# Neighbourhood attention bias: from a VectorE addition on the scores to a matmul that accumulates into them

## The diff under test

The queries and the attention's output keep their order: the reversed views of the two evictions are gone. The bias addition on VectorE is gone too. Instead, after the two score matmuls of a latent block, two more matmuls multiply a constant reversing matrix (`C_FLIP`, 128x128) with the bias tile's 256 columns and accumulate into the same two banks; TensorE waits for the masked bias there.

```diff
@@ attention, TensorE @@
+                    local = kind == "na" and s == 0
                     for a in range(2):
                         i = mm(PS[:, a, 0:nk], q[64 * a:64 * a + 64, h, s * T + qt * 128:s * T + (qt + 1) * 128],
-                               k[64 * a:64 * a + 64, h, k0:k0 + nk], True, True)
+                               k[64 * a:64 * a + 64, h, k0:k0 + nk], True, not local)
+                    if local:
+                        pe.wait_ge(*bias_masked.at(l, 1))
+                        for a in range(2):
+                            i = mm(PS[:, a, 0:T], cst[:, C_FLIP:C_FLIP + 128],
+                                   nab[:, 2 * h + a, (2 - 2 * qt) * 64:(2 - 2 * qt) * 64 + T], False, True)
                     i.then_inc(scores.sem, 1)
@@ eviction of the projections, ScalarE (VectorE alike) @@
-                    elif u["name"] == "nq":
-                        nc.scalar.activation(tiles_turned(o), query_tiles(bank[:, 0:w]), ACT.Copy, scale=0.125)\
-                            .then_inc(w_act.sem, 1)
-                    elif u["name"] == "dq":
+                    elif u["name"] in ("dq", "nq"):
                         nc.scalar.activation(o, bank[:, 0:w], ACT.Copy, scale=0.125).then_inc(w_act.sem, 1)
@@ eviction of the attention's output, ScalarE @@
-                                nc.scalar.activation(dst, src[:, :, ::-1],
-                                                     ACT.Copy).then_inc(at_act.sem, 1)
+                                nc.scalar.activation(dst, src, ACT.Copy).then_inc(at_act.sem, 1)
@@ attention, VectorE @@
-                        if kind == "na" and s == 0:
-                            dve.wait_ge(*bias_masked.at(l, 1))
-                            near = (2 - 2 * qt) * GRID_W
-                            step(nc.vector.tensor_tensor(PS[:, 0:2, 0:T], PS[:, 0:2, 0:T],
-                                                         nab[:, 2 * h:2 * h + 2, near:near + T], ALU.add))
                         nc.vector.reduce_max(nmx[:, i_ % 2, :], PS[:, 0:2, 0:nk], axis=AX.X,
                                              negate=True).then_inc(maxes.sem, 1)
```

More of the change, by code:

```diff
@@ L280, in build @@
         PS = ctx.enter_context(nc.psum_tensor("PS", [128, 8, 512], f32))
[L282 to L288, removed]
         def unit_of(i, n=1):
@@ L1569, in _ @@
                                 o = region[u["name"]][:, u["ch"], 0:w]
[L1570 to L1573, removed]
+                            if u["name"] in ("dq", "nq"):
                                 nc.vector.tensor_scalar(o, bank[:, 0:w], 0.125, None, ALU.mult).then_inc(w_dve.sem, 1)
@@ L1622, in attention @@
                     if i_ < nb:
-                        kind, s, qt, h = blocks[i_]
+                        s = blocks[i_][1]
                         nk = 2 * T if s == 0 else T
```

## The computation

```python
def na_latent(q, k, v, k_ctx, v_ctx, rpb):
    ...
    def row_fn(args):
        ...
        bias = rpb[:, dr_idx][:, :, dc_idx].transpose(0, 2, 1, 3)
        s_loc = jnp.einsum('bqhd,biqjhd->bhqij', q_row, kwin).astype(jnp.float32) * scale \
            + bias.astype(jnp.float32)[None]
        s_ctx = jnp.einsum('bqhd,bkhd->bhqk', q_row, kc).astype(jnp.float32) * scale
        s = jnp.concatenate([s_loc.reshape(B, NA_HEADS, GRID_W, nloc), s_ctx], axis=-1)
        p = jax.nn.softmax(s, axis=-1).astype(v.dtype)
        p_loc = p[..., :nloc].reshape(B, NA_HEADS, GRID_W, kr, NA_WIN_C)
        p_ctx = p[..., nloc:]
        return jnp.einsum('bhqij,biqjhd->bqhd', p_loc, vwin) + jnp.einsum('bhqk,bkhd->bqhd', p_ctx, vc)
```

## The kernel as it stood

| what | value |
|---|---|
| time, median of 3 runs | 2243.92 us (2242.35 to 2247.21) |
| profiled execution: its own time / span of the profile | 2242.35 us / 2240.5 us |
| mean granted TensorE clock | 0.945 |
| TensorE matmul busy | 1878.8 us, 84% |
| TensorE weight load busy | 1137.8 us, 51% |
| VectorE busy | 711.1 us, 32% |
| ScalarE busy | 462.4 us, 21% |
| DMA | 562.54 MB, mean 251 GB/s |
| chain that ended last, by engine | PE 70%, DMA 14%, DVE 7%, SPq 5% |

### Its profile

How to read it: one execution, slowest core, us unless ns; L and a number is a source line. 1 busy time by engine, 2 the same in 40 slices (tenths; PEclk the granted TensorE clock), 3 DMA queues, 4 the chain that set the end, 5 groups by cost and what they waited for, 6 DMA issues and landing times.

```text
span 2240.5 us, 25027 instructions
## 1 busy us (share of the span) xinstructions
PE 1878.8 (84%) x10042; PEld 1137.8 (51%) x10042; DVE 711.1 (32%) x1130; ACT 462.4 (21%) x806; POOL 109.2 (5%) x150
## 2 busy tenths in 40 slices
PE   6999999999999689888888989999998656555554
PEld 3888765666777333333333388967886211111111
DVE  2372354433333521122222165455445201010101
ACT  2312333322222300000000052343334100000000
POOL 1060000000000000000000034000000000000000
PEclk9999999999999799999999999999999788888888
DMA  9423233334446499999999863444578799999996
GB/s 293 117 77 102 80 122 109 99 99 136 130 138 236 183 379 358 383 383 384 384 369 411 305 160 94 118 123 118 170 232 294 313 409 409 409 410 410 410 410 277
DMA packets 318017, 562.54 MB, mean 251 GB/s; under 512 B 11964, under 2 KB 208620, under 8 KB 317932
## 3 DMA queue, kind: packets, MB, share of 16 engines
q1 hardware_dynamic: 315564, 554.11, 67.8%
q0 software_dynamic: 1824, 5.12, 1.2%
q10 hardware_dynamic: 544, 2.10, 0.2%
HBM read 560.24 MB, written 1.05 MB: 251 GB/s over the span
## 4 chain that ended last, share of the span: by engine, by line
PE 70%; DMA 14%; DVE 7%; SPq 5%; issue 2%; ACT 1%; POOL 0%; DVEq 0%; POOLq 0%; ACTq 0%
PE PS L670 43%; PE PS L1062 19%; DMA e_wr<-in_moe_w 12%; SPq L648 5%; PE PS L729 2%; DMA ring<-in_w_mod 2%; PE PS L1018 2%; PE PS L858 1%; PE PS L735 1%; DVE arena L1817 1%; DVE wr L1446 1%; DVE arena L1489 1%; DVE arena L1824 0%; DVE hTr L1477 0%; PE PS L745 0%
## 5 line engine op out<-in xcount | busy, mean ns | idle before, releaser
L670 PE MATMUL PS<-hTr,wr 128*128 128x512 f32 (+1 forms) x2688 | 514.6, 348 | 5.1 <-DVE hTr L1477 5.1
L670 PEld LDWEIGHTS PS<-hTr,wr 128*128 128x128 f32 x2688 | 427.4, 190 | 72.9 <-issue 9.5
L1062 PE MATMUL PS<-arena 128*32 128x512 f32 (+1 forms) x960 | 288.4, 671 | 82.0 <-DMA nab<-in_moe_w 43.8
L1446 DVE TENSOR_TENSOR wr<-ring,wr 128x1024 fp32r<-128x1024 f32 x152 | 187.7, 1236 | 226.4 <-ACT wr L1104 226.3
L1062 PE MATMUL PS<-e_h,arena 128*64 128x512 f32 (+1 forms) x624 | 171.1, 709 | 65.4 <-DMA arena<-in_moe_w 36.6
L1104 ACT ACTIVATE wr<-ring 128x1024 fp32r<-128x1024 f32 x152 | 160.6, 1057 | 296.8 <-PE PS L670 279.4
L1062 PE MATMUL PS<-arena,e_h 128*64 128x512 f32 (+1 forms) x576 | 164.7, 680 | 61.1 <-DMA e_wr<-in_moe_w 32.2
L670 PE MATMUL PS<-wr,hTr 128*128 128x512 f32 x816 | 187.9, 390 | 4.1 <-DVE wr L1446 2.2
L1062 PEld LDWEIGHTS PS<-arena 128*32 128x32 f32 (+1 forms) x960 | 81.8, 136 | 200.3 <-issue 194.8
L1824 DVE TENSOR_TENSOR arena<-arena,PS 128x512 f32<-128x512 f32 x24 | 15.4, 683 | 502.7 <-PE PS L1062 502.7
L670 PEld LDWEIGHTS PS<-wr,hTr 128*128 128x128 f32 x816 | 152.0, 188 | 37.6 <-DVE wr L1446 3.1
(11 more groups left out here) (171 smaller groups left out, 1982.3 us busy)
## 6 DMA issues: line engine op xcount, KB each, us to landing
arena<-in_moe_w SPq DMA_DIRECT2D x192, 1024.0 KB, 17.8
e_h<-in_moe_w SPq DMA_DIRECT2D x90, 1024.0 KB, 15.9
ring<-in_w_in SPq DMA_DIRECT2D x136, 512.0 KB, 4.8
e_wr<-in_moe_w SPq DMA_DIRECT2D x64, 1024.0 KB, 18.3
ring<-in_w_mod SPq DMA_DIRECT2D x96, 512.0 KB, 6.2
nab<-in_moe_w SPq DMA_DIRECT2D x32, 1024.0 KB, 18.1
ring<-in_w_br SPq DMA_DIRECT2D x64, 256.0 KB, 5.9
ring<-in_w_out SPq DMA_DIRECT2D x16, 512.0 KB, 4.5
```

Of the source, the lines that this page charges most:

```text
L670: return nc.tensor.matmul(o, a, b, start=first, stop=last)
L1062: ins = nc.tensor.matmul(PS[g * R:(g + 1) * R, bank + h, :], src[:, k, g * R:(g + 1) * R], space[:, kk * D + h * 512:kk * D + (h + 1) * 51 ...
L1446: nc.vector.tensor_tensor(wr[:, j % 2, 1, :], ring[:, slot, :], wr[:, j % 2, 0, :].bitcast(f32), ALU.subtract).then_inc(w_lo.sem, 1)
```

## Forecast, written ahead of the run

TensorE was taken to bound the latent attention stage: 16.4 us of added matmuls, less a little returned, nothing for additions or evictions, net +15 us. Forecast 2259 us, 8 times in 10 between 2252 and 2264.

## Measured

The kernel now needs 0.57% more time.

The changed kernel is slower: 2259.31 us median (2254.28 to 2260.77, 4 runs) against 2245.57 us for the kernel before beside it (2242.35 to 2247.53, 4 runs). The ratio is 1.0057, 95% interval 1.0042 to 1.0074, which is 12.8 us (9.4 to 16.6). The medians differ by 13.7 us.

The account below looks back on a forecast made before the run.

Parts of the forecast that it names:

- TensorE bounds the stage: Latent stream's neighbourhood attention, both layers: TensorE busy 51.89 of 52.00, 48.00 of 48.00 and 32.00 of 32.00 us.
- The addition was off the path: Latent attention blocks: the sixteen removed VectorE additions, 0.70 us each and 11.2 us in all, did not set the end.
- the 1.4 us of that wait: Layer 1's attention: TensorE's waits on VectorE work, 1.4 us, counted as a little that returns.
- The price of the matmuls: Latent attention blocks: 32 added fp32 matmuls at 0.51 us each, priced from the rotary matmuls, 16.4 us on TensorE.
- The saving hoped for from consecutive equal weights: Added matmuls on TensorE: consecutive ones with equal weights may overlap somewhat better; no separate size given.
- Both terms of the net: Latent attention, both layers: 16.4 us of added matmuls, and a little returned, with 1.4 us of TensorE waits named; net +15 us.
- Nothing takes the delay back later: After the merge of each layer: expert stages start once it ends, so nothing later recovers the delay.
- The way to the other side: Latent attention: TensorE's busy time hides exponential waits, matmuls fill them, shorter score chain leaves about 2236 us; faster given 0.03.
- The evictions without reversed columns count for nothing: Evictions, four calls each on ScalarE and VectorE and six of attention output, on engines with slack: nothing counted.

## Afterwards

### Why the prediction was right

The forecast was a kernel slower by about 15 us, at 2259 us in a range of 2252 to 2264. It came out at 2259.31 us, slower by 12.8 us in the comparison (9.4 to 16.6) and by 13.7 us in the medians. That the direction and the main cause came out is no luck; that the median lies within half a microsecond of the forecast is, as the paragraph on the price shows.

**TensorE bounds the stage: right, and the main cause.** The change moves 32 fp32 matmuls of 128x128 by 256 columns onto the engine that had no idle time in the stretch: it was busy all of 48.00 and 32.00 us in two stretches of it before, and still is. Without those matmuls, and so with no bias at all, the kernel took 2242.05 us; with them, 2259.31; with each pair issued twice, 2268.94. In the traces each pair lengthens layer 0's eight blocks by 6.9 us, the first pair as the second, which is 0.87 and 0.86 us a block. By time the second pair cost less than the first, 9.6 us; its trace lacks two stretches at half clock outside these blocks, and why is open. With the same matmuls in fp32r, the rounded type of the gate matmuls, the kernel took 2245.33 us, as before the change: what costs is the time that the matmuls hold TensorE, 0.43 us for one in fp32 and 0.12 in fp32r. The Trainium skill says in "FP8 and Floating Point Precision", section "TensorE Precision Notes", that true fp32 takes four passes through the array; this case's trace agrees in kind, with 0.43 against 0.12 us for the same shape, a factor of 3.5.

**The addition was off the path: right for layer 0, nearly so for layer 1.** Taking it away (with the reversed views, and without any bias matmul) shortened layer 0's blocks by 0.2 us where eight additions of 0.70 us had been made, and making it twice left the kernel within 3.6 us of before. The reason given, that VectorE mostly waited for TensorE before the additions, shows that VectorE had time to spare, not that the chain of the scores had; the doubled addition shows that. In layer 1 the blocks took 2.3 us longer with the addition than without: 0.8 us of one wait of TensorE for VectorE (1.4 us with it, 0.6 without), and about 1.6 us, by an estimate from a longer stretch, for 3.4 us at half clock. That this stretch is the addition's doing is not shown, as three of the four kernels without the addition have one as long just behind the blocks. In all, the kernel without addition and without matmuls was 3.8 us faster than the one before (1.8 to 6.1). The prediction had listed the 1.4 us of that wait, which is indeed gone in the changed kernel, and had nothing for the clock.

**The price of the matmuls: too high by a fifth.** The prediction took 0.51 us each, from the busy time of the rotary matmuls of the same shape, 16.4 us in all. Each pushed the queue by 0.43 us in layer 0, and the sum in the traces is 13.2 us over both layers. The busy time of a short group contains the recorded tail of its last matmul, in which the next one already runs: the pair is recorded as 1.13 us, but the next matmul starts 0.96 us after it, and the work behind is pushed by 0.87 us. The trace of the kernel before already had the right price. Two rotary matmuls there, four records, and the instruction behind them:

```profile
137.76 1.03 PE L670 MATMUL PS<-arena,cst 128*128 128x256 f32 x4
138.62 0.61 PE L670 MATMUL PS<-par,arena 128*128 128x128 f32 x4
```

The group is recorded as 1.03 us, 0.51 a matmul, and the next instruction starts after 0.86 us, 0.43 a matmul. The Trainium skill gives, in "TensorE: Matmul & The Clock Gate", section "Single matmul latency", the latency of a single bf16 matmul as a constant, 166 ns warm, plus a time in proportion to its columns. The 0.17 us between recorded end and next start lie near that constant, but the profile models the ends of matmuls, so they do not measure it. The saving hoped for from consecutive equal weights is not seen: the added matmuls have a weight load for each of their 64 records.

Both terms of the net made it too high: 16.4 us of matmuls where the traces show 13.2, and 1.4 us returned where they show 2.5, so 15 us where layer 0's and layer 1's attention show 10.7. What made up for it was in no term: 1.7 us more behind the last block, where the changed kernel's trace has 3.4 us at half clock that the kernel before lacks; the time before, 2243.92 us in the forecast and 2245.57 in the comparison; and 1.3 us between the traces and the medians that are not located. That these cancelled the 4.3 us is the luck in the hit.

**Nothing takes the delay back later: right.** The traces before and after are 12.3 us apart behind layer 0's attention and still 12.2 us apart when layer 1's attention begins, with layer 0's expert stage between; behind layer 1's attention they are 16.2 us apart, and 17.8 at the end.

**The way to the other side** (TensorE's queue waiting on exponentials, so that the matmuls fill idle time and the shorter chain leaves 2236 us; that is 8 us less than before, where sixteen times 0.70 us would make 11.2): it falls with the doubled addition, 11.2 us more in that chain for 1.3 us of time (0.7 below to 3.6 above).

**The evictions without reversed columns count for nothing: right.** They were not timed apart from the addition, but the six evictions of the attention's output took 597 ns each with the reversed view and 596 without, and addition and views together are worth 0.2 us in layer 0's blocks.

### What to carry to other kernels

Where TensorE is busy throughout, an elementwise addition that moves into a matmul's accumulation costs the time that the added matmuls hold TensorE, and the engine that is relieved gives back only what TensorE had waited for it. Whether it is free in a stage where TensorE waits was not tried here. Price an added matmul by how far it pushes the next instruction, read from two starts in the timeline, and not by its busy time. In fp32 the multiplication with a constant reversing matrix cost as much as the rotary matmuls of its shape, 0.43 us; where the values allow a rounded type, fp32r made it 3.5 times cheaper here and the form came out even with the addition.

### What the runs showed of the hardware that was not expected

The same wait of TensorE was followed by half clock (a granted clock of 0.50, 1.2 GHz) in some executions and not in others. Six kernels were traced, once each. Just ahead of layer 1's attention all six have one wait of TensorE of 2.1 us: in three, half clock of 6.8 us begins 2.1 us after it, and costs 3.2 us there (14.27 against 11.10 us between the same two instructions of VectorE); in three nothing follows. Behind layer 1's attention all six have one of 1.7 us: in three, half clock of 3.4 us begins 0.5 to 1.5 us after it, in three it does not. Between the two stands the wait that the addition lengthens: the two kernels with the addition, where it was 1.4 and 2.1 us, have 3.4 us at half clock behind it (from 1533.5 and 1537.9 us), and the four without, where it was 0.6 us or less, have none. That a shorter wait kept the clock up is therefore possible and not shown; it would take several traces of one kernel. Other stretches at half clock came and went between executions of unlike kernels, near 50, 170 and 371 us, and set the profiled spans apart by up to 5.6 us before the changed code began; spans of single executions are therefore compared here stage by stage.
